# The RG-LRU recurrence by single tiles, with the own-token slabs of each step in one batch

**Trace summary.** One profiled execution on the slowest core, in us unless ns is written; L12 is line 12 of the kernel. 1 busy time (PEld: TensorE's weight loads), 2 busy tenths in 40 slices (PEclk: granted clock), 3 DMA queues, 4 the chain that ended last, 5 costly groups with the idle time before them and its releaser, 6 DMA issues.

```text
span 691.4 us, 6877 instructions; the slowest of 8 cores (675.7 to 691.4 us)
## 1 busy us (share of the span) xinstructions
PE 618.2 (89%) x2828; PEld 365.3 (53%) x2828; DVE 260.7 (38%) x402; ACT 232.6 (34%) x302; POOL 1.4 (0%) x7
## 2 busy tenths in 40 slices
PE   2998699889797998999999999999999998449994
PEld 2876365346542666466656657475656564214332
DVE  4570714523302221125181553628281635340112
ACT  4550411334002121212551635454552536520011
POOL 0000000000000000000000000000000000000000
PEclk9999798999899999899999999999999999769998
DMA  8939853995559776999859395775757799979991
GB/s 244 297 128 308 309 174 118 320 343 230 220 191 327 273 273 217 316 335 348 312 199 379 131 355 206 264 299 199 256 198 289 257 323 343 375 267 327 357 395 46
DMA packets 32239, 185.78 MB, mean 269 GB/s; under 512 B 3856, under 2 KB 6288, under 8 KB 13264
## 3 DMA queue, kind: packets, MB, share of 16 engines
q1 hardware_dynamic: 31824, 184.16, 76.6%
q10 hardware_dynamic: 384, 1.18, 0.5%
HBM read 184.80 MB, written 0.52 MB: 268 GB/s over the span
## 4 chain that ended last, share of the span: by engine, by line
PE 69%; DMA 12%; DVE 10%; ACT 5%; SPq 2%; issue 1%; DVEq 0%; ACTq 0%
PE ps L945 67%; DMA raw_ring<-in_slab_u 7%; DVE xc L631 3%; DMA raw_ring<-in_slab_g_mla 2%; DMA raw_ring<-in_slab_g_lru 2%; SPq L333 1%; DMA raw_ring<-in_slab_wk 1%; DVE lo_ring L598 1%; PE ps L952 1%; SPq L326 1%; DVE ii L658 1%; ACT xc L401 1%; DVE ud L624 1%; ACT sqx L392 0%; ACT whi L374 0%
## 5 line engine op out<-in xcount | busy, mean ns | idle before, releaser
L945 PE MATMUL ps<-h,whi 128*128 128x512 f32 x640 | 202.7, 398 | 16.0 <-DVE lo_ring L598 14.4
L945 PEld LDWEIGHTS ps<-h,whi 128*128 128x128 f32 x640 | 119.6, 190 | 58.7 <-DVE lo_ring L598 17.0
L945 PE MATMUL ps<-raw_ring,hown 128*64 128x512 f32 (+1 forms) x424 | 102.7, 625 | 7.1 <-DMA raw_ring<-in_slab_g_mla 3.9
L945 PE MATMUL ps<-h,lo_ring 128*128 128x512 f32 x192 | 75.5, 393 | 0.0
L945 PEld LDWEIGHTS ps<-raw_ring,hown 128*64 128x64 f32 x424 | 29.8, 146 | 63.6 <-issue 50.0
L945 PE MATMUL ps<-h,lo_late 128*128 128x512 f32 x128 | 49.8, 389 | 0.0
L641 DVE TENSOR_TENSOR ii<-ii,xc 128x512 f32<-128x512 f32 x16 | 11.1, 692 | 100.4 <-ACT ii L414 100.4
L598 DVE TENSOR_TENSOR lo_ring<-raw_ring,whi 128x1024 fp32r<-128x1024 f32 x24 | 29.3, 1223 | 50.1 <-ACT whi L374 49.5
L413 ACT ACTIVATE rr<-ps,vec 128x512 f32<-128x512 f32 x16 | 11.0, 688 | 93.1 <-PE ps L945 93.1
L374 ACT ACTIVATE whi<-raw_ring 128x1024 fp32r<-128x1024 f32 x24 | 25.2, 1050 | 50.6 <-DMA raw_ring<-in_slab_u 50.6
L945 PEld LDWEIGHTS ps<-h,lo_ring 128*128 128x128 f32 x192 | 36.6, 191 | 8.0
(11 more groups left out here) (235 smaller groups left out, 757.2 us busy)
## 6 DMA issues: line engine op xcount, KB each, us to landing
raw_ring<-in_slab_g_lru SPq DMA_DIRECT2D x16, 1024.0 KB, 11.9
raw_ring<-in_slab_g_mla SPq DMA_DIRECT2D x15, 1024.0 KB, 12.9
raw_ring<-in_slab_u SPq DMA_DIRECT2D x24, 512.0 KB, 8.8
raw_ring<-in_slab_m_mla SPq DMA_DIRECT2D x10, 1024.0 KB, 11.5
raw_ring<-in_slab_o_mla SPq DMA_DIRECT2D x9, 1024.0 KB, 7.5
raw_late<-in_slab_u SPq DMA_DIRECT2D x16, 512.0 KB, 9.7
raw_late<-in_slab_o_lru SPq DMA_DIRECT2D x8, 1024.0 KB, 9.1
raw_ring<-in_slab_m_lru SPq DMA_DIRECT2D x8, 1024.0 KB, 7.4
```

What stands on the lines that cost most here:

```text
L945: return pe.matmul(o, l, r, start=start, stop=stop, skip_group_check=True)
```

**Old kernel.**

| | before |
|---|---|
| median of 3 runs | 691.67 us (691.2 to 693.55) |
| profiled execution, its own time | 693.17 us |
| span of its slowest core (core 3) | 691.4 us |
| spans of the 8 cores | 675.7 to 691.4 us |
| granted TensorE clock, 8 cores | 0.955 to 0.971 |
| PE busy | 618.2 us, 89% of the span |
| DVE, ACT busy | 260.7 us, 232.6 us |
| DMA | 185.78 MB, mean 269 GB/s |

**Task.**

```
h = rms_norm(x); q_lat, kv_lat, k_rope, g_mla, u, g_lru, m_mla, m_lru = split(h @ w_in)
y_mla = (attend(q_lat, kv_lat, k_rope) * silu(g_mla)) @ w_o_mla
xc = causal_dwconv(u, conv_w, conv_b)                  # 4 taps over tokens
r, i = sigmoid(xc @ w_rg + b_rg), sigmoid(xc @ w_ig + b_ig)   # 16 blocks of 128 x 128
log_a = -8 * r * softplus(-lam); a = exp(log_a)
hs[t] = a[t] * hs[t-1] + sqrt(-expm1(2 * log_a)) * (i * xc)   # scan over 512 tokens
y_lru = (hs * silu(g_lru)) @ w_o_lru
x = x + (sigmoid(m_mla) * y_mla + sigmoid(m_lru) * y_lru) @ w_out
x = x + (p @ w_ple) * sigmoid(rms_norm(x) @ w_ple_gate);  return rms_norm(x)
```

**Change tried.** The feature slabs of the recurrence become `f`: 0.5 MB again, but for one tile and half of the contraction, two per tile. Convolution, gates, decay and scan go by one tile. Each step has its own-token slabs (three, and one `o_lru`) in one batch behind the second `f` slab, and eight m_lru slabs stand behind the gates of the last tile. The f slabs 0, 1 and the first of 2 go into the attention. The slabs of kv are now called `u` 0 and 1, and no g_mla slab stands in the q and kv stage. The angles and softplus move to the stage of q. `places_of` takes in more areas, and the first transfer of x is one tile instead of two. Bank numbers and buffers follow.

```diff
-    fill = one("g_mla", 3, KD) + do("g_mla_out") + one("g_lru", 0, KD) + do("g_lru_out") + one("m_mla", 0, 4) + do("g_lru_turn") + one("m_mla", 4, KD) + do("m_mla_out")
+    fill = one("g_mla", 0, KD) + do("g_mla_out") + one("g_lru", 0, KD) + do("g_lru_out") + one("m_mla", 0, KD) + do("m_mla_out")
...
-    order = u(8, 0) + u(9, 0) + u(8, 1) + u(9, 1) + one("q", 0, 1) + u(8, 2) + do("x_sum") + one("q", 1, 2) + u(9, 2) + do("x_spread") + one("q", 2, 4) + do("q_out")
-    order += one("g_mla", 0, 1) + u(8, 3) + do("kv_out", 0) + do("q_turn") + one("g_mla", 1, 2) + do("q_sum") + one("g_mla", 2, 3) + u(9, 3) + do("kv_out", 1)
-    order += do("kr") + one("nope", 0, 2) + do("kr_turn") + do("kv_sum") + one("nope", 2, 4) + do("nope_out") + do("kv_spread") + more(2) + do("nope_turn")
-    order += more(1) + do("kv_turn") + more(2) + one("rope", 0, 2) + do("rope_out") + do("wk", 0, 0) + do("wk", 0, 1) + more(2) + do("qa_turn", 0) + more(1) + do("rope_turn") + more(2)
-    for i in range(2):
-        if i:
-            order += do("wk", 1, 0) + do("wk", 1, 1) + more(2) + do("qa_turn", 1) + more(2)
-        order += do("scores", i) + more(3) + do("p_turn", i) + more(2) + do("latent", i) + more(2) + do("wv", i, 0) + do("wv", i, 1) + do("gated", i)
-        order += (more(2) if i == 0 else u(0, 0)) + do("o_turn", i) + more(1)
-    for p in range(PAIRS):
-        if p:
-            order += u(p, 0)
-        n = (2, 2, 2, 1) if p < 2 else (2, 2, 1, 0)
-        order += (do("xc", p - 1) if p else []) + more(n[0]) + (one("o_lru", 2 * p - 4, 2 * p - 2) if p > 1 else []) + u(p, 1) + more(n[1])
-        order += (do("gate", p - 1, 0) + do("sig", p - 1, 0) if p else []) + u(p, 2)
-        order += (do("gate", p - 1, 1) + do("sig", p - 1, 1) if p else []) + more(n[2]) + (do("decay", p - 1) if p else []) + u(p, 3)
-        order += (do("scan", p - 1) if p else []) + do("conv", p) + more(n[3])
-    p = PAIRS - 1
-    order += more(2) + one("o_lru", 2 * p - 2, 2 * p) + do("xc", p) + do("gate", p, 0) + do("sig", p, 0) + more(1) + do("gate", p, 1) + do("sig", p, 1) + do("decay", p)
-    order += more(KD) + do("scan", p) + one("o_lru", 2 * p, 2 * p + 2) + do("merge") + one("ple", 0, KP) + do("merge_turn") + do("ple_out")
+    order = u(0, 0) + u(1, 0) + u(0, 1) + u(1, 1) + one("q", 0, 1) + u(0, 2) + do("x_sum") + one("q", 1, 2) + u(1, 2) + do("x_spread") + one("q", 2, 4) + do("q_out")
+    order += u(0, 3) + do("kv_out", 0) + do("q_turn") + u(1, 3) + do("kv_out", 1) + do("q_sum") + do("kr") + do("kv_sum")
+    order += one("nope", 0, 2) + do("kv_spread") + do("kr_turn") + one("nope", 2, 4) + do("nope_out") + more(2) + do("nope_turn") + do("kv_turn") + more(1)
+    order += one("rope", 0, 2) + do("rope_out") + do("wk", 0, 0) + do("wk", 0, 1) + more(2) + do("qa_turn", 0) + do("rope_turn") + f(0, 0)
+    order += do("scores", 0) + more(3) + do("p_turn", 0) + more(3) + do("latent", 0) + more(3) + do("wv", 0, 0) + do("wv", 0, 1) + more(2)
+    order += do("wk", 1, 0) + do("gated", 0) + f(0, 1) + do("o_turn", 0) + more(1) + do("wk", 1, 1) + more(1) + do("qa_turn", 1) + more(1)
+    order += do("scores", 1) + more(2) + f(1, 0) + do("p_turn", 1) + more(3) + do("latent", 1) + do("scale", 0) + do("conv", 0) + more(3)
+    order += do("wv", 1, 0) + do("wv", 1, 1) + do("gated", 1) + do("xc", 0) + more(1) + f(1, 1) + do("o_turn", 1) + more(4) + f(2, 0) + do("g_lru_turn")
+    for c in range(KD - 4):
+        order += (f(c + 2, 0) if c else []) + do("gate", c) + do("sig", c) + do("scale", c + 1) + do("decay", c) + do("conv", c + 1)
+        order += f(c + 2, 1) + do("scan", c) + do("xc", c + 1) + more(3) + (one("o_lru", c - 1, c) if c else [])
+    c = KD - 4
+    order += f(c + 2, 0) + do("gate", c) + do("sig", c) + do("scale", c + 1) + more(1) + do("decay", c) + do("conv", c + 1)
+    order += f(c + 2, 1) + do("scan", c) + do("xc", c + 1) + more(1) + one("o_lru", c - 1, c)
+    order += do("gate", c + 1) + do("sig", c + 1) + do("scale", c + 2) + more(1) + do("decay", c + 1) + do("conv", c + 2)
+    order += f(c + 3, 0) + do("scan", c + 1) + do("xc", c + 2) + more(1) + one("o_lru", c, c + 1)
+    order += do("gate", c + 2) + do("sig", c + 2) + more(1) + do("decay", c + 2) + f(c + 3, 1) + do("scan", c + 2)
+    order += do("scale", c + 3) + do("conv", c + 3) + do("xc", c + 3) + more(3) + one("o_lru", c + 1, c + 2)
+    order += do("gate", c + 3) + do("sig", c + 3) + one("o_lru", c + 2, c + 3) + do("decay", c + 3) + do("scan", c + 3) + more(KD)
+    order += one("o_lru", c + 3, c + 4) + do("merge") + one("ple", 0, KP) + do("merge_turn") + do("ple_out")
...
+    grant(AT_RING, 2 * RING_PLACES, -1)
+    grant(AT_KV + 2 * G, 6, at[("q", 0, 1)], following(("kv_turn", 0, 0)))
+    grant(AT_SGT, 2, at[("f", 1, 1)], following(("g_lru_turn", 0, 0)))
+    grant(AT_KV, 10, at[("wv", 1, 1)])
+    grant(AT_SG, 2, at[("gate", 0, 0)])
+    grant(AT_HI, 4, at[("gate", KD - 1, 0)])
+    grant(0, KD // 2, at[("f", KD - 1, 0)])
+    grant(KD // 2 * G, KD // 2, at[("f", KD - 1, 1)])
+    grant(AT_KR, 1, at[("wv", 1, 1)])
+    grant(AT_QR + G, 1, at[("wv", 1, 1)])
...
+    recurrence = at[("f", 2, 0)]
...
-        split_due.setdefault(slabs[max(split_slabs[n - AHEAD], s - AHEAD_SLABS)], []).append(n)
-    u_slabs = [s for s in split_slabs if slabs[s][0] == "u"]
+        due = max(due, split_slabs[n - AHEAD], s - (7 if s > recurrence else 3))
+        split_due.setdefault(slabs[due], []).append(n)
...
+        F_BANK = [4, 5] + [c % 2 for c in range(2, KD)]
...
-            X_BEFORE = {0: (0,), 1: (1,), 2: (2, 3), 4: (4, 5), 5: (6, 7)}
+            X_BEFORE = {1: (1,), 2: (2, 3), 4: (4, 5), 5: (6, 7)}
             sp.dma_start(vec[:], vectors).then_inc(vec_landed, 16)
+            sp.dma_start(xraw[:, 0], xt[:, 0]).then_inc(x_first, 16)
...
+                if s == 0:
+                    sp.dma_start(xraw[:, 1], xt[:, 1]).then_inc(x_landed[0], 16)
...
+            def conv_start(c):
+                if c:
+                    act.wait_ge(xc_free, c)
+                act.wait_ge(u_scaled, c + 1)
+                act.activation(xc[:], ud[:], ACT.Identity, bias=vec[:, V_CB + c:V_CB + c + 1],
+                               scale=vec[:, V_CW + 3 * KD + c:V_CW + 3 * KD + c + 1]).then_inc(xc_started, 1)
+            def xc_high(c):
+                act.wait_ge(conv_done, c + 1)
                 act.activation(xchi[:], xc[:], ACT.Copy).then_inc(xc_hi, 1)
+            def sigmoids(c):
+                if c:
+                    act.wait_ge(lru_done, c)
+                act.wait_ge(slab_used, used("gate", c, 0))
+                act.activation(rr[:], ps[:, 2], ACT.Sigmoid, bias=vec[:, V_BRG + c:V_BRG + c + 1]).then_inc(ri_ready, 1)
+                act.activation(ii[:], ps[:, 3], ACT.Sigmoid, bias=vec[:, V_BIG + c:V_BIG + c + 1]).then_inc(ri_ready, 1)
+            def decay(c):
+                if c == 0:
                     act.wait_ge(sp_ready, 1)
+                act.wait_ge(ri_ready, 2 * c + 2)
+                step(act.activation(mult[:], rr[:], ACT.Tanh, scale=sp8[:, c:c + 1]))
+                step(act.activation(rr[:], rr[:], ACT.Exp, scale=nsp8[:, c:c + 1]))
                 act.activation(asq[:], rr[:], ACT.Square).then_inc(decay_ready, 1)
+            def spread(c):
+                act.wait_ge(spread_ready, c + 1)
                 act.activation(mult[:], mult[:], ACT.Sqrt).then_inc(spread_root, 1)
...
+                    act.wait_ge(sp_asked, 1)
+                    act.activation(spt[:, 1], spt[:, 0], ACT.Exp, scale=-1.0).then_inc(sp_exp, 1)
+                    act.wait_ge(angle_ready, 1)
+                    act.activation(sin[:], tab[:, 0], ACT.Sin).then_inc(sin_ready, 1)
+                    act.activation(cos[:], tab[:, 0], ACT.Sin, scale=0.5).then_inc(sin_ready, 1)
...
+            def scale(c):
+                dve.wait_ge(slab_used, used("f", c, 1))
+                dve.tensor_tensor(ud[:], ps[:, F_BANK[c]], rs[:], ALU.mult).then_inc(u_scaled, 1)
+            def conv(c):
+                dve.wait_ge(u_scaled, c + 1)
+                dve.wait_ge(xc_started, c + 1)
+                for late in range(1, CONV_K):
+                    col = V_CW + (CONV_K - 1 - late) * KD + c
+                    step(dve.scalar_tensor_tensor(xc[:, late:], ud[:, 0:S - late], vec[:, col:col + 1], xc[:, late:], ALU.mult, ALU.add))
                 dve.sem_inc(conv_done, 1)
+            def xc_low(c):
+                dve.wait_ge(xc_hi, c + 1)
                 dve.tensor_tensor(xclo[:], xc[:], xchi[:].bitcast(F32), ALU.subtract).then_inc(xc_lo, 1)
+            def gated_input(c):
+                dve.wait_ge(ri_ready, 2 * c + 2)
+                step(dve.tensor_tensor(ii[:], ii[:], xc[:], ALU.mult))
+                dve.sem_inc(xc_free, 1)
+            def spread(c):
+                dve.wait_ge(decay_ready, c + 1)
                 dve.scalar_tensor_tensor(mult[:], asq[:], 1.0, mult[:], ALU.add, ALU.mult).then_inc(spread_ready, 1)
+                if c == 0:
```

(190 more changed lines are left out.)

103 lines of the change are left out of this document (42 added, 61 removed).

**Predicted.** The prediction took TensorE to bound the kernel where the change acts, except where its gating chain stands bare, with DMA then setting the end. From 691.7 us, 8 us (tail) and 12 us (upstream) came off: about 672 us, range 658 to 687.

**Outcome.** The kernel needs nearly the same time, 0.4% more.

The change made the kernel slower by 0.4%: 694.88 us against 692.6 us (medians, runs on the same chips), ratio 1.004 with a 95% interval of 1.0025 to 1.0055. The forecast was 672 us. In some executions the cores of one die show a lower clock and end some per cent later: the medians here are of all executions, the ratios and their intervals leave those out, and every view is of a core that was not so slowed.

What follows compares the result with a forecast made beforehand.

Steps and rivals of the forecast that it cites:

- The 20.5 us of idle time behind the last feature slab go, and some 6 us of slow matmuls: Around the last scan: halved chain steps and eight held m_lru slabs remove TensorE's waits and slow matmuls, 26 us taken alone.
- The early stages give about 12 us.: Upstream: most of the 6.2 and 3.7 us waits go; feature slabs in attention and smaller first x transfer give 4 us.
- Twice as many table switches on ACT stay hidden.: In the recurrence: doubled ACT table switches cost nothing visible, since ACT is half idle there.
- Waiting for out and ple_gate slabs gives back 18 us.: In the tail: DMA sets the end, seven more slabs stand behind the last feature slab; 18 us lost, about 8 us gained.
- Sum: 691.7 - 8 - 12.: Whole kernel: 691.7 us less about 8 us in the tail and about 12 us upstream, about 672 us.
- The way to the other side: Bare kv norm chains, ACT switches stalling the last tiles' gates, DMA eating the tail gain: 697 us; chance of slower 0.11.

**Why the prediction failed.**

The main cause of the outcome: behind 540 us the changed kernel is bound by its stream of slabs, at 346 GB/s without a pause from 560 to 680 us. What TensorE gains ahead of that stretch it spends waiting for out and ple_gate slabs (29.3 us of waits; none before the change). With half the bytes of those slabs left out the changed kernel took 659.43 us and the old kernel, with the same left out, 693.45 us.

- **"The 20.5 us of idle time behind the last feature slab go, and some 6 us of slow matmuls", 26 us in all.** Right for TensorE by itself. From the end of the last feature slab to the start of the last o_lru slab it took 38.1 us before and 25.6 us after, with seven more slabs of 1.7 us in it: about 24.5 us gained. The waits for the scan's output and for the split convolution are gone.
- **"The early stages give about 12 us."** Somewhat high. The last feature slab ends 21.3 us sooner, of which the seven slabs that now stand behind it make 12 us; about 9 us are the early stages'. The waits for `z` (6.2 to 0.3 us) and `ptl` (3.7 us to none) went as said, but the wait for low parts grew from 14.4 to 23.0 us, and one of 3.4 us for `wkz` came. Both steps together, 38 us, are near the 33.7 us by which TensorE reaches its last o_lru slab sooner, and the 34.0 us that the change is worth with the stream out of the way.
- **"Twice as many table switches on ACT stay hidden."** Right: ACT's busy time rose by 40 us, yet from 180 to 540 us TensorE was busy for 347.7 us, against 347.1 us. The doubled switches cannot explain the result, as the 659.43 us were reached with all of them.
- **"Waiting for out and ple_gate slabs gives back 18 us."** This is the step that failed. That TensorE would wait for them was right, but not how long: it waited 29.3 us in the trace, and leaving out half their bytes gave 35.5 us (694.88 - 659.43). The 18 us are the price of the six or so slabs more behind the last feature slab, at 2.9 us each. (At the measured 346 GB/s a slab takes 3.0 us, which for six slabs is less than 1 us.) What was missed is that the stream sets the whole end, and so takes the gain of the early stages too, and that its bytes come later: the bytes landed by 560 us were taken as given, while 42.0 MB were left then and not 39.9 MB, 6 us at that rate. A part of this comes from the held slabs themselves, which free no place while they wait: with seven of the eight used earlier, the queues of cores 0 to 3 moved 284 instead of 241 GB/s from 480 to 540 us, and the changed kernel took 689.02 us, though TensorE then stood bare for 7.0 us at the last scan. Another part may come from the attention, where feature slabs had come in and the queue stood nearly still for some 22 us (7 us before). On the mean of the cores that lag was 6.8 MB at 180 us and 2.7 MB at 480 us. No run took the feature slabs out of the attention, so their part stays open.
- **"Sum: 691.7 - 8 - 12."** The form of the sum was wrong too. Once the stream sets the end, an early gain of TensorE cannot be added to what the tail still gains. It counts only if it lets the stream start its last, saturated stretch with fewer bytes left. Here more were left. The trace of the old kernel gives a bound for this: its stream ended at about 676 us, 15.4 us before the last instruction, where the changed kernel ended 11.4 us after its last slab had landed (681.5 us). With the same bytes left at 560 us, all of the change together could give those 4 us and, as an estimate, 5 us more from closing the dip near 617 us (two slices of 3.3 us at 170 and 32 GB/s in place of some 350), not 20.
- **The way to the other side, "it ends at 697 us".** Of its three parts, one came in full and is why this figure lay near: DMA ate the whole gain of the tail, and that of the early stages with it. The wait for low parts ahead of 180 us did grow (12.8 to 17.7 us), and ACT's added switches did not set the end.

With eight slabs held back alone, the old kernel took 693.64 us against 692.87 us: the last o_lru slab started 12.1 us sooner, and 10.9 us of waiting for ple_gate slabs came in its place.

On the rate, the Trainium skill, "HBM Reference", section "Specifications (TRN2)", states about 358 GB/s for each core of a pair when both stream, and about 425 GB/s for one alone. This trace comes near the first: 346 GB/s over 120 us, with all cores running the same stream. The 431 GB/s in two slices shortly before the stream ends would fit the second, but no view here shows that the other core of the pair was quiet then.

**What to carry to other kernels.**

When a kernel streams its weights through a fixed set of places, draw two clocks for any change of order: the engine's, and the stream's. For the second, add up the bytes that have landed by the moment from which the queue never pauses again; the end can be no sooner than that moment plus the bytes left divided by the saturated rate. A slab that is held back to fill a gap frees its place later, and the queue pauses for want of a place and leaves bytes for the end. So a filled idle gap in TensorE can be worth nothing, and a bare gap can even be the faster choice.

**What the runs showed of the hardware.**

Halving the bytes of 32 late slabs was worth 35.5 us in the changed kernel's order and nothing in the old one's, at nearly equal total time (694.88 and 692.6 us): the time alone does not tell which of two limits a kernel is at. A switch of ACT's table cost 1.28 us and nothing beside it. The timeline of ACT in the changed kernel (start, us), in the gates of tile 14:

```profile
552.98 0.72 ACT L433 ACTIVATE mult<-rr,sp 128x512 f32<-128x512 f32 x1
553.72 1.28 ACT L434 ACT_TABLE_LOAD   x1
555.01 0.73 ACT L434 ACTIVATE rr<-rr,nsp 128x512 f32<-128x512 f32 x1
```

The load begins 0.02 us after one operation ends and the next begins 0.01 us after the load. The last tile's chain from its gates to the scan's output, with three such loads, took about 10 us (568.0 to 578.4 us) and was wholly covered by the held slabs.
